# Row loads spread by TensorE, a later load of the mixing weights, four split places instead of six

**Profiler page.** How to read it: one execution, slowest core, us unless ns; L and a number is a source line. 1 busy time by engine, 2 the same in 40 slices (tenths; PEclk the granted TensorE clock), 3 DMA queues, 4 the chain that set the end, 5 groups by cost and what they waited for, 6 DMA issues and landing times.

```text
span 436.1 us, 5404 instructions; the slowest of 8 cores (429.9 to 436.1 us)
## 1 busy us (share of the span) xinstructions
PE 398.9 (91%) x2002; PEld 259.6 (60%) x2002; DVE 233.7 (54%) x386; ACT 186.3 (43%) x316; POOL 49.9 (11%) x56
## 2 busy tenths in 40 slices
PE   2899999999999899999999999999999999868673
PEld 2799768787878655448888888787333533111110
DVE  1865998999856811449999798865400210000001
ACT  2753476422284732348777597864110410101000
POOL 0005049513222100100000000200000000000000
PEclk9999999999799999999999999999999999997998
DMA  7939499513499999969999999999999999999992
GB/s 197 347 131 304 133 273 309 188 50 123 138 290 347 333 302 270 349 207 237 302 344 349 325 312 342 343 322 278 347 339 352 295 336 338 342 277 327 347 335 87
DMA packets 35053, 121.75 MB, mean 279 GB/s; under 512 B 4305, under 2 KB 5457, under 8 KB 34897
## 3 DMA queue, kind: packets, MB, share of 16 engines
q1 hardware_dynamic: 35026, 121.40, 86.5%
HBM read 121.12 MB, written 0.26 MB: 278 GB/s over the span
## 4 chain that ended last, share of the span: by engine, by line
PE 60%; issue 20%; DVE 8%; DMA 7%; SPq 2%; ACT 1%; POOLq 0%; POOL 0%; DVEq 0%; ACTq 0%
PE ps L1519 7%; PE ps L1512 7%; PE ps L1521 7%; PE ps L1520 7%; DMA rows_gained<-in_gains 5%; PE ps L1525 5%; PE ps L1356 2%; PE ps L1358 2%; PE ps L1357 2%; DMA xT<-in_x_cols 2%; PE ps L1367 2%; PE ps L1368 2%; PE ps L1438 2%; PE ps L1369 2%; PE ps L1385 1%
## 5 line engine op out<-in xcount | busy, mean ns | idle before, releaser
L892 DVE TENSOR_TENSOR low<-raw,whi 128x1024 fp32r<-128x1024 f32 x81 | 94.6, 1223 | 18.9 <-ACT whi L464 18.5
L464 ACT ACTIVATE whi<-raw 128x1024 fp32r<-128x1024 f32 x93 | 93.1, 1055 | 12.3 <-DMA raw<-in_stream 7.5
L1512 PE MATMUL ps<-raw,y_own 128*64 128x512 f32 x240 | 57.9, 616 | 8.1 <-DMA raw<-in_stream 7.1
L1512 PEld LDWEIGHTS ps<-raw,y_own 128*64 128x64 f32 x240 | 15.8, 138 | 42.5 <-issue 25.5
L1519 PE MATMUL ps<-whi,yhi 128*128 128x512 f32 x96 | 39.0, 406 | 0.4 <-DVE ylo L1212 0.3
L1521 PE MATMUL ps<-whi,ylo 128*128 128x512 f32 x96 | 37.7, 392 | 0.0
L1520 PE MATMUL ps<-low,yhi 128*128 128x512 f32 x96 | 37.6, 391 | 0.0
L790 POOL TENSOR_TENSOR rst<-stat,half 128x1 f32<-128x1 f32 x9 | 5.9, 657 | 264.4 <-DVE stat L1185 119.5
L799 POOL TENSOR_TENSOR low<-raw,whi 128x1024 fp32r<-128x1024 f32 x12 | 28.6, 2398 | 40.9 <-ACT whi L464 40.9
L1512 PE MATMUL ps<-raw,hid_own 128*64 128x512 f32 x88 | 24.1, 625 | 8.4 <-DMA raw<-in_stream 8.2
L1356 PE MATMUL ps<-whole_hi,whi 128*128 128x512 f32 (+1 forms) x80 | 30.7, 384 | 0.8 <-DVE conv_acc L1039 0.8
(11 more groups left out here) (290 smaller groups left out, 708.1 us busy)
## 6 DMA issues: line engine op xcount, KB each, us to landing
raw<-in_stream SPq DMA_DIRECT2D x219, 512.0 KB, 13.3
xT<-in_x_cols SPq DMA_DIRECT2D x4, 512.0 KB, 10.8
lnw_bc<-in_ln_w SPq DMA_DIRECT2D x1, 1024.0 KB, 24.0
rows_gained<-in_gains SPq DMA_DIRECT2D x2, 512.0 KB, 16.3
h<-in_x SPq DMA_DIRECT2D x1, 512.0 KB, 9.6
ws<-in_w_s SPq DMA_DIRECT2D x1, 512.0 KB, 19.4
rows_gained<-in_gains SPq DMA_DIRECT2D x4, 128.0 KB, 14.8
pad<-in_key_pad SPq DMA_DIRECT2D x1, 256.0 KB, 16.2
```

The costliest lines, as they stand in the source:

```text
L464: nc.scalar.activation(whi[:, PLACE[k] % W_SLOTS, :], raw_tiles[raw_slot(k)][:], ACT.Copy).then_inc(hi_done, 1)
L892: V_.tensor_tensor(low_tiles[raw_slot(k)][:], raw_tiles[raw_slot(k)][:], whi[:, s, :].bitcast(f32), ALU.subtract).then_inc(lo_done, 1)
L1512: last = T.matmul(ps[HALF * hf:HALF * hf + HALF, bank, :], operands[hf], raw_tiles[raw_slot(k)][:, 512 * hf:512 * hf + 512], start=first, ...
```

**Starting point.**

- time, median of 3 runs: 442.63 us (442.24 to 473.82)
- time of the profiled execution: 437.79 us
- its span, slowest core: 436.1 us
- PE / DVE / ACT / POOL busy: 91% / 54% / 43% / 11%
- moved by DMA: 121.75 MB, mean 279 GB/s
- unit loads: 219 of 512 KB, 13.3 us from issue to landing (median)
- `ln_w` spread by DMA over 128 partitions: 1024 KB, 24.0 us
- gains spread by DMA: 2 of 512 KB (16.3 us), 4 of 128 KB (14.8 us)
- `w_s`: 512 KB, 19.4 us

**Task.**

```python
def rms_norm(x, w):
    return x * rsqrt(mean(square(x)) + RMS_EPS) * w

def chunked_gmlp(h, w_in, ln_w, ln_b, w_s, b_s, w_out):
    u, v = split(gelu(h @ w_in), 2)
    v = layer_norm(v, ln_w, ln_b).reshape(b, s // 128, 128, 8, 256)
    ws = where(causal, w_s, 0)                    # w_s: 8 x 128 x 128
    mixed = einsum('gts,bcsgd->bctgd', ws, v) + b_s.T[:, :, None]
    return (u * mixed) @ w_out

h = x                                             # 512 x 1024, float32
for layer in range(2):
    g = norm_gains[layer]                         # 4 x 1024
    y = rms_norm(h, g[0])
    y = attn_ssm_mixer(y, ...) if layer == 0 else chunked_gmlp(y, ...)
    h = h + rms_norm(y, g[1])
    y = (silu(y2 @ w_gate) * (y2 @ w_up)) @ w_down   # y2 = rms_norm(h, g[2]); hidden 2816
    h = h + rms_norm(y, g[3])
```

**Change tried.**

- A norm gain is loaded as one row of 4 KB; TensorE spreads it to all partitions by a product with a row of ones into PSUM, and ScalarE copies it to `rows_gained`. `ln_w` is loaded as one row beside `ln_b`, spread by four products, and read by VectorE from PSUM.
- `w_s` is laid out beforehand so that it loads in rows of 4 KB. It no longer loads before the ring's first turn: it goes to a tile that is also a unit's place (`tail_at + UNIT`, the unit `U_OUT0 + 34`), and SyncE issues it between the units `U_OUT0 + 43` and `U_OUT0 + 44`, after a wait until the units below `second_keys` (now `U_OUT0 + 35`) are used.
- The high parts have 4 places (`W_LATE`) instead of 6 from the unit `U_SPLIT` on. The other two join the ring, as do two more tiles (`L_SLOTS`): 32 places instead of 28, and 39 units in the first lap instead of 36.
- Some semaphores are merged (`cmp_dve`).

```diff
-W_SLOTS = 6
+W_SLOTS, W_LATE = 6, 4
+W_KEPT = W_SLOTS - W_LATE
 R_SLOTS = 11
-Y_SLOTS, K_SLOTS, X_SLOTS, F_SLOTS = 8, 2, 3, 2
+Y_SLOTS, K_SLOTS, X_SLOTS, F_SLOTS, L_SLOTS = 8, 2, 3, 2, 2
 HALF = P // 2
-ALL_SLOTS = R_SLOTS + Y_SLOTS + X_SLOTS + F_SLOTS + 2 * K_SLOTS
+ALL_SLOTS = R_SLOTS + W_KEPT + Y_SLOTS + X_SLOTS + F_SLOTS + L_SLOTS + 2 * K_SLOTS
 C_RING = [(U_OUT0 + i) % R_SLOTS for i in range(R_SLOTS)] + list(range(R_SLOTS, ALL_SLOTS))
 HID_SLOTS, HID_TILES = 2, 8
-FIRST_LAP = (C_RING[:R_SLOTS] + [ALL_SLOTS + i for i in range(W_SLOTS)] + C_RING[R_SLOTS:]
-             + [ALL_SLOTS + W_SLOTS + i for i in range(HID_SLOTS)])
+FIRST_LAP = (C_RING[:R_SLOTS + W_KEPT] + [ALL_SLOTS + i for i in range(W_LATE)] + C_RING[R_SLOTS + W_KEPT:-K_SLOTS]
+             + [ALL_SLOTS + W_LATE] + C_RING[-K_SLOTS:] + [ALL_SLOTS + W_LATE + 1 + i for i in range(HID_SLOTS)])
...
             first_f = first_x + X_SLOTS + K_SLOTS
-            second_keys = first_f + F_SLOTS
+            first_l = first_f + F_SLOTS
+            second_keys = first_l + L_SLOTS + 1
...
+                elif u == first_l:
+                    sp.wait_ge(ssm_mm, SSM_DIAG)
...
-            def gain(layer, k, tokens):
-
-                if tokens == P:
-                    sp.dma_start(rows_gained[:], gains[layer, k:k + 1, :].broadcast_to([P, D_MODEL])).then_inc(gain_loaded, 16)
-                    return
-                for hf in range(2):
-                    sp.dma_start(rows_gained[HALF * hf:HALF * hf + HALF, 0:512],
-                                 gains[layer, k:k + 1, 512 * hf:512 * hf + 512].broadcast_to([HALF, 512])).then_inc(gain_loaded, 16)
+            def gain(layer, k):
+
+                sp.dma_start(rows_gained[0:1, :], gains[layer, k:k + 1, :]).then_inc(gain_loaded, 16)
...
                 load(u)
                 if u == second_keys - 1:
-                    sp.wait_ge(ssm_mm, SSM_DIAG)
-                    sp.dma_start(ws[:], w_s[0].rearrange("g t s -> t g s")).then_inc(gmlp_loaded, 16)
-                    sp.dma_start(lnw_bc[:], ln_w[0:1, :].broadcast_to([P, WIDTH])).then_inc(gmlp_loaded, 16)
                     sp.wait_ge(y_gated, 1)
-                    gain(0, 1, P)
+                    gain(0, 1)
             ends = (U_DN0, U_OUT1, U_DN1)
             u = first_turn
             for m in range(3):
                 while u < ends[m]:
                     load(u)
                     u += 1
+                    if u == U_DN0 - 8:
+                        sp.wait_ge(unit_used, second_keys)
+                        sp.dma_start(ws[:].rearrange("p g t -> p (g t)"), w_s[:, :]).then_inc(ws_loaded, 16)
                 sp.wait_ge(h_done, m + 1)
                 if m == 1:
 
                     sp.wait_ge(hsq_done, 2)
-                    sp.dma_start(lnb_row[:], ln_b[0:1, :]).then_inc(lnb_loaded, 16)
+                    sp.dma_start(ln_rows[0:1, :], ln_b[0:1, :]).then_inc(ln_loaded, 16)
+                    sp.dma_start(ln_rows[32:33, :], ln_w[0:1, :]).then_inc(ln_loaded, 16)
                 layer, post = divmod(m + 1, 2)
-                gain(layer, 1 if post == 0 else 3, P if m == 0 else HALF)
+                gain(layer, 1 if post == 0 else 3)
...
+            def spread_gain(m):
+
+                pe.wait_ge(gain_loaded, 16 * (m + 1))
+                for hf in range(2):
+                    c = slice(512 * hf, 512 * hf + 512)
+                    if m < 2:
+                        last = T.matmul(ps[:, B_GAIN[hf], :], ones[0:1, :], rows_gained[0:1, c], start=True, stop=True)
+                    else:
+                        last = T.matmul(ps[HALF * hf:HALF * hf + HALF, B_GAIN_OWN, :], ones[0:1, 0:HALF], rows_gained[0:1, c],
+                                        start=True, stop=True)
+                last.then_inc(gain_spread, 1)
...
+            pe.wait_ge(pt_out, 2 * HEADS)
+            spread_gain(0)
             rows(U_OUT0, KT, whole_product, mixed_tile, out0_hold, first=KT - TAIL)
             boundary(0)
```

More of the change, by code:

```diff
@@ L86, with hi_slot @@
 PLACE = {k: i for i, k in enumerate(SPLIT)}
+EARLY = PLACE[U_SPLIT]
 ON_POOL = range(U_XBC, U_OUT0)
+def hi_slot(k):
+    i = PLACE[k]
+    return i % W_SLOTS if i < EARLY else W_KEPT + (i - EARLY) % W_LATE
 def hi_count(k):
@@ L166, in build @@
     whole_hi, whole_lo = at("whole_hi", [P, KT, SEQ], f32r), at("whole_lo", [P, KT, SEQ], f32r)
-    unit_at += [y_at + i * UNIT for i in range(Y_SLOTS)]
+    unit_at += [w_at + i * UNIT for i in range(W_KEPT)] + [y_at + i * UNIT for i in range(Y_SLOTS)]
     f_at = base[0]
@@ L175, in build @@
     group_0, group_1 = ([k_at + (GROUPS * part + g) * UNIT for part in range(2)] for g in range(GROUPS))
-    unit_at += [x_at + i * UNIT for i in range(X_SLOTS)] + group_0 + [f_at + i * UNIT for i in range(F_SLOTS)] + group_1
+    unit_at += [x_at + i * UNIT for i in range(X_SLOTS)] + group_0 + [f_at + i * UNIT for i in range(F_SLOTS)]
     sq, sq_sum = at("sq", [P, KT, SEQ], where=f_at), at("sq_sum", [P, SEQ], where=f_at + KT * SEQ)
@@ L213, in build @@
     y_whole = at("y_whole", [P, KT, P], where=tail_at)
-    ws = at("ws", [P, 8, P], where=base[0] - 8 * P)
-    lnw_bc = at("lnw_bc", [P, WIDTH])
+    ws = at("ws", [P, 8, P], where=tail_at + UNIT)
+    assert base[0] == tail_at + 2 * UNIT
+    unit_at += [base[0] + i * UNIT for i in range(L_SLOTS)] + group_1
+    base[0] += L_SLOTS * UNIT
     rows_gained = at("rows_gained", [P, D_MODEL])
@@ L229, in build @@
     wsT = at("wsT", [P, 8, HALF], where=hid_at + (WT + FT + KT) * HALF)
-    lnb_row = at("lnb_row", [1, WIDTH], where=hid_at + (WT + FT + KT + 8) * HALF)
+    ln_rows = at("ln_rows", [HALF, WIDTH], where=hid_at + (WT + FT + KT + 8) * HALF)
     pairs = at("pairs", [P, P], where=hid_at + (WT + FT + KT + 8) * HALF + WIDTH)
@@ L235, in build @@
     assert base[0] <= k_at
-    unit_at += [w_at + i * UNIT for i in range(W_SLOTS)] + [hid_at + 2 * (FT - HID_TILES) * P + i * UNIT for i in range(HID_SLOTS)]
+    unit_at += [w_at + i * UNIT for i in range(W_KEPT, W_SLOTS)] + [tail_at + UNIT] + [hid_at + 2 * (FT - HID_TILES) * P + i * UNIT for i in range(HID_SLOTS)]
     assert 2 * HID_TILES * P == HID_SLOTS * UNIT and unit_at[-HID_SLOTS] >= late_end
@@ L254, in build @@
         cols_loaded, gain_loaded = sem("cols_loaded"), sem("gain_loaded")
-        pad_loaded, w2_loaded, gmlp_loaded, lnb_loaded = (
-            sem("pad_loaded"), sem("w2_loaded"), sem("gmlp_loaded"), sem("lnb_loaded"))
+        pad_loaded, w2_loaded, ws_loaded, ln_loaded, gain_spread, gain_out, lnw_spread = (
+            sem("pad_loaded"), sem("w2_loaded"), sem("ws_loaded"), sem("ln_loaded"), sem("gain_spread"),
+            sem("gain_out"), sem("lnw_spread"))
         dve_step, pool_step, consts_made = sem("dve_step"), sem("pool_step"), sem("consts_made")
@@ L275, in build @@
             sem("ysq_done"), sem("y_normed"), sem("y_tr"), sem("mixs_out"))
-        blk_done, hid_fold, hid_sum, cmp_mm = sem("blk_done"), sem("hid_fold"), sem("hid_sum"), sem("cmp_mm")
-        hid_tanh, cmp_silu, cmp_out = sem("hid_tanh"), sem("cmp_silu"), sem("cmp_out")
+        blk_done, hid_fold, cmp_mm, cmp_dve = sem("blk_done"), sem("hid_fold"), sem("cmp_mm"), sem("cmp_dve")
+        hid_tanh = sem("hid_tanh")
         tanh_done, z_tanh = sem("tanh_done"), sem("z_tanh")
@@ L285, in build @@
             sem("mixa_out"))
-        cbiased, cexp_done, cscaled, cpt_out = sem("cbiased"), sem("cexp_done"), sem("cscaled"), sem("cpt_out")
+        cexp_done, cpt_out = sem("cexp_done"), sem("cpt_out")
         rows_done, rowsq_done, gained_done, diag_done, h_done, h_tr, yhi_done, ylo_done, y_act, y_dve = (
@@ L318, in build @@
         B_NEXT = ((0, 1, 4, 5), (6, 7, 4, 5), (6, 7, 4, 5))
-        B_ROWS = ((6, 7), (0, 1))
+        B_ROWS, B_GAIN, B_GAIN_OWN, B_LNW = ((6, 7), (0, 1)), (2, 3), 3, (0, 1, 4, 5)
         def xbc_bank(j):
@@ L348, in build @@
         HID_TR, CMP_KV, CMP_QK, CMP_TR = range(1, 5)
+        HID_SUM, CMP_SILU, CMP_OUT, CMP_BIASED, CMP_SCALED = range(1, 6)
         SSM_SEG, SSM_CB, SSM_STATE, SSM_OFF, SSM_DIAG = range(1, 6)
@@ L459, in hi @@
                 act.wait_ge(raw_loaded[raw_slot(k)], 16 * raw_count(k))
-                if k >= U_SPLIT and SPLIT[PLACE[k] - W_SLOTS] < U_OUT0:
+                if EARLY <= PLACE[k] < EARLY + W_LATE:
                     act.wait_ge(unit_used, U_OUT0 + R_SLOTS + W_SLOTS)
                 elif PLACE[k] >= W_SLOTS:
-                    act.wait_ge(unit_used, SPLIT[PLACE[k] - W_SLOTS] + 1)
-                nc.scalar.activation(whi[:, PLACE[k] % W_SLOTS, :], raw_tiles[raw_slot(k)][:], ACT.Copy).then_inc(hi_done, 1)
+                    act.wait_ge(unit_used, SPLIT[PLACE[k] - (W_LATE if PLACE[k] > EARLY else W_SLOTS)] + 1)
+                nc.scalar.activation(whi[:, hi_slot(k), :], raw_tiles[raw_slot(k)][:], ACT.Copy).then_inc(hi_done, 1)
             last_square = []
@@ L588, in _ @@
             tanh(2)
-            act.wait_ge(cbiased, 1)
+            act.wait_ge(cmp_dve, CMP_BIASED)
```

(85 more changed lines are left out.)

**After the run.** The kernel now needs 6.1% more time.

The changed kernel took 468.91 us (median of 4 runs, 467.94 to 470.65) beside 442.44 us of the kernel before: a ratio of 1.0612 (1.0568 to 1.0656), 26.5 us slower. It moved 119.16 MB instead of 121.75 MB. Its profiled execution has a span of 466.2 us on the slowest core, core 3.

The account below looks back on a forecast made before the run. The weight stream was taken as the bound: restart moved +21 us, three more units +5, mixing weights +1.6, gains -3, some us less for undisturbed loads, about +22 us. Forecast 464 us, 80% between 454 and 472.

Parts of the forecast that it names:

- The stream sets the end: Whole kernel: weight loads keep the DMA engines busy from 240 us at 315 to 330 GB/s, so remaining bytes and standstills set the end.
- Where the stream stops and goes on: SyncE's load queue at the new wait: runs dry near 184 us, restarts when unit 34 is used at 218.5 us.
- How long the rest takes: Loads behind the new wait: 144 units and the mixing weights, 76.0 MB at 326 GB/s, take 233 us, ending near 452 us.
- three windows behind 240 us: Profile stretches of the kernel before, after 240 us; their mean rate was given as 326 GB/s.
- The sum: Whole kernel: +21, +5, +1.6 and -3 us, some us less for undisturbed loads, about +22 us in all; 464 us forecast.
- the move of the restart: Weight loads at the new wait: they start again later than in the kernel before, by +21 us.
- three units more: Loads behind the wait: three additional units must still be loaded after it, +5 us.
- mixing weights +1.6: Loads behind the wait: the mixing weights now load there too, adding 1.6 us.
- gains away: Spread norm-gain loads: 2.5 MB taken out, 1 MB of it behind 190 us, saving about 3 us.
- loads that nothing disturbs: Remaining weight loads: some us less because they run undisturbed; no exact size given.
- The way to the other side: Remaining loads at 340 GB/s take 223.5 us; with TensorE earlier at unit 34, about 448 us, within 2%; chance of same 0.09.
- Four split places hidden under the stream: TensorE's split products: four places for high parts may cost a bubble, but the weight loads cover it; no size given.

**Why the prediction was right, and where it was short.**

The main cause of the slowdown is the wait put in front of the load of the mixing weights. SyncE's program issues all loads in one order, so a wait for the mixing weights' place is a wait for every unit behind them. With that wait alone added to the kernel before, the time went from 442.1 to 470.7 us, a ratio of 1.066 (1.062 to 1.070); with the load moved 25 units later in the changed kernel, where it waits for nothing new, the time was the old one, a ratio of 1.0025 (0.9996 to 1.0054). The change itself took 468.9 us, 1.061 times the kernel before.

- **The stream sets the end: right.** The prediction took the weight stream for the limit and let the end move with the time at which it restarts. From 240 to 430 us the changed kernel's DMA share was 1.00. The strongest evidence is a wait of TensorE: in the changed kernel it stood 16.7 us for the row of `ln_w`; with that row issued 23 us earlier, and the wait in front of the mixing weights kept, TensorE's wait was gone and the kernel still took 1.061 times as long as the kernel before. TensorE then waited 26.0 us for late units instead of 10.8.
- **Where the stream stops and goes on: right in kind, 2 us off at its end and 5 at its start.** The forecast had the queue dry near 184 us and the restart at 218.5 us. The trace has a DMA share of 0.85 in 172 to 180 us and 0.01 in the ten behind it, so the queue was dry near 179 us, and the mixing weights were issued at 220.8 us. The first split product started at 198.4 instead of 196.1 us, which is the 2 us. When the queue ran dry changes nothing, as what lies behind the wait stays the same.
- **How long the rest takes: right.** 76.0 MB at 326 GB/s were to take 233 us. They took from 221 to about 456 us, 235 us, or 323 GB/s; the share of 450 to 460 us is 0.63, which puts the end of the stream at 456. The 326 GB/s are not the mean of the forecast's three windows behind 240 us, as it says, but of the first two; all three, by their lengths, give 322 GB/s and 236 us. With the same wait moved twelve units later, so that 6.3 MB fewer lie behind the restart, the kernel took 449.0 us, 19.7 us less by the ratios.
- **The sum: 5 us short, and its nearness is in part luck.** The forecast was 464 us, the measurement 468.9. The term that was mis-sized is the move of the restart, put at +21 us, which sets the old restart at 197.5 us. In the kernel before, the queue issued its next unit at 193.1 us already, so the restart moved by 27.7 us. With the other terms at 326 GB/s (three units more +4.8, mixing weights +1.6, gains away -3.2) that makes 30.9 us; the streams ended near 427 and 456 us, 29 apart, so that some 2 us are left, as an estimate, for loads that nothing disturbs, where the forecast took off 2.6. So the terms of the traces come to 29 us where the forecast has 22, and the two profiled executions lie 30 us apart. The medians lie only 26.5 us apart, as the profiled execution of the kernel before (437.79 us) was 4.7 us quicker than its median and that of the changed kernel (467.94 us) only 1.0 us. That is the luck in it.
- **The way to the other side: its sum does not come out, and it did not happen.** 76.0 MB at 340 GB/s from 218.5 us end at 442 us, 15 us behind the end of the old stream. By the forecast's own reckoning that is 457 us and not 448, unless the place of the mixing weights comes free 9 us earlier. The windows behind 240 us had 327, 328 and 330 GB/s.
- **Four split places hidden under the stream: right for the changed kernel.** With six places for the high parts again and the wait kept it took 468.5 us, a ratio of 1.061.

The restart of the stream in the kernel before (start us, us of the stretch, five units), then the last window of its stream and that of the changed kernel's (DMA share and GB/s stand last):

```profile
193.08 6.73 SPq L391 DMA_DIRECT2D raw<-in_stream  x5
```

```profile
426.00:428.00 2.00, 1.65 (x8) 0.45 (x8) 0.00 (x0) 0.00 (x0) 0.00 (x0) 1.00 0.45 182
```

```profile
456.00:458.00 2.00, 1.60 (x9) 0.45 (x8) 0.00 (x0) 0.00 (x0) 0.00 (x0) 1.00 0.28 113
```

What the rest of the change is worth was overrated in the expectations behind the prediction. With the load of the mixing weights moved 25 units later, so that no new wait holds the units, the row loads, the extra places and the late load of the mixing weights were expected to bring some 6 us and brought none: with four places for the high parts and with six the ratios were 1.0025 and 1.002, and both intervals hold 1. The 2.6 MB saved are 8 us of the stream. The windows show where they went. In the kernel before, the DMA share was 1.00 and 0.99 in 280 to 300 and 300 to 320 us. Without the new wait it was 0.83 and 0.79 with four places and 0.85 and 0.87 with six; for six places that is 20 x 0.15 + 20 x 0.12 = 5.4 us more of standing still. In 172 to 200 us the share was 0.66 with six places as against 0.83, another 28 x 0.17 = 4.8 us. Over these same stretches SyncE waits for TensorE to free places.

With four places one of SyncE's waits is again not for a place: it stood 6.4 us for ScalarE's squares before it issued the rows of `ln_b` and `ln_w`. No unit was issued from 281.8 to 289.4 us, and the DMA share of 288 to 292 us was 0.62.

```profile
SPq L450 <- ACT squares L483: 6.4, 1, 6.4
```

TensorE is later, too: its first whole-unit product of the gMLP started at 306.0 us before, at 320.8 us with four places and at 315.8 us with six. From that product to the end of the span there are 130.1 us before, 15.3 of them waits for late units, and 124.8 us with six places, with 10.7 us of such waits. So TensorE started 9.8 us later and waited 4.6 us less: the saved bytes turned into shorter waits, which the later start used up. That this alone holds the time is argued from one trace of each kernel; no run made the stage of the split units as short as before with the rows kept.

Two things go with the longer stage. From its first to its last split product it took 109.5 us before, 116.5 us with six places and 123.4 us with four. The places are one: six instead of four, both without the new wait, shortened it by 7 us. The spreading products and what follows them are the other, argued from the timelines, as no run left them out. With six places the products with one row take 5.7 us, and 3.4 us at half clock behind them cost 1.7 us more; that is 7.4 us, an estimate, for the 7.0 us that this stage is longer than before. In the kernel without the wait and with four places, a stretch of TensorE's timeline (start us, us of one or of the run, line, what):

```profile
250.16 0.39 PE L1545 MATMUL ps<-whi,hid 128*128 128x512 f32 x1
250.39 0.38 PE L1812 MATMUL ps<-ident,prod 128*128 128x128 f32 x2
250.70 1.98 PE L1735 MATMUL ps<-rows_gained,ones 1*128 1x512 f32 x4
253.54 0.77 PE L1543 MATMUL ps<-whi,hid 128*128 128x512 f32 x1 [0.86 <-DVE low L916]
254.10 0.63 PE L1544 MATMUL ps<-low,hid 128*128 128x512 f32 x1
...
259.22 0.61 PE L1544 MATMUL ps<-low,hid 128*128 128x512 f32 x1
259.65 0.42 PE L1545 MATMUL ps<-whi,hid 128*128 128x512 f32 x1
259.90 0.40 PE L1543 MATMUL ps<-whi,hid 128*128 128x512 f32 x1
```

The four products with one row take 2 us, a wait for a low part follows, and then the products start 0.43 us apart until 259.65 us, after which they start 0.23 us apart again; the granted clock of 240 to 260 us is 0.83. So TensorE ran at its level of 1.2 GHz for some 6 us behind the spread. The Trainium skill, "TensorE: Matmul & The Clock Gate", section "Wait — 56ns, not 53.3ns?", gives 426.7 ns from start to start for 512 columns at 1.2 GHz and 215.7 ns at 2.4 GHz; by that rule the trace agrees on the first, and on the second within 0.02 us.

**What to carry to other kernels.**

When one queue issues all loads in order, the price of a wait in it is not that of its own transfer but that of everything behind it: count which units have been issued when the wait begins, when it ends, and how long the transfers already queued last. A load that needs a late place belongs where the stream's own wait already asks for that place; here, moving it 25 units on was worth 26 us by the ratios (1.061 and 1.0025). And bytes taken out of a stream need not bring time: here 2.6 MB brought none, while SyncE waited for places and TensorE came later to the units. So look at the waits for places, and at what the change adds to TensorE, first.

**What the runs showed that was not expected.**

- A row of 8 KB landed 16.2 us after its issue (311.5 to 327.8 us), as it stood in the queue behind units already issued. Before the wait was put in, a unit took 13.3 us from issue to landing (median), after it 18.5 us. The Trainium skill, "DMA: Bandwidth & Descriptors", section "Queues, rings and completion order", says that each DMA engine takes up descriptors in the order of its ring; by that rule a small load is as late as what stands before it, and the trace agrees. A small load should be issued ahead of the units that it is needed with: issued at 288.8 us, the row cost TensorE no wait.
- A short run of products with one row (2 us at 250.7 us) and a gap of 0.86 us were followed by 6 us at half of TensorE's clock. In the kernel with six places and no wait, eight such products (3.7 us at 304.9 us) were followed, with no gap, by products 0.43 us apart from 309.3 to 312.7 us, 3.4 us. But the four products at 251.0 us of that same kernel, behind which no low part was late, were followed by products 0.23 us apart and a granted clock of 1.00. So spreading a row over the partitions with TensorE may cost more than its own products; what decides it these runs do not show.
- The mixing weights in rows of 4 KB landed 6.9 us after their issue, in an empty queue, where 19.4 us were taken before in rows of 512 B behind other loads. The two are not compared at the same depth of the queue, so how much the longer rows give stays open.
